# Modulation sums by a stationary block of ones in four column groups, with a copied row and one product to turn it

**Profile.** The page is one execution under the profiler, slowest core; times in us unless marked ns, Lnnn a source line. Parts: engine busy times, 40 slices in busy tenths (PEclk is TensorE's granted clock), DMA queues, the critical chain, the costliest instruction groups (busy, mean ns, idle before and its releaser), DMA issues.

```text
span 3223.7 us, 42317 instructions
## 1 busy us (share of the span) xinstructions
PE 3185.3 (99%) x15432; PEld 2627.2 (81%) x15432; DVE 2061.8 (64%) x2484; ACT 1482.1 (46%) x1838; POOL 491.1 (15%) x743
## 2 busy tenths in 40 slices
PE   8999999999998999999999999999999999999998
PEld 7888888888777888888988888888878877888886
DVE  6777775556886567777876464656666754445556
ACT  4444444444336444344445345544455554544443
POOL 1111116947660001111100000000000100000000
PEclk9999999999999999999999999999999999999999
DMA  7888885556442678888876565546866643665654
GB/s 244 279 275 277 280 256 196 196 189 196 144 152 85 198 232 277 279 279 276 274 261 215 188 189 178 180 136 177 165 150 190 189 131 98 176 197 182 210 182 150
DMA packets 317405, 655.37 MB, mean 203 GB/s; under 512 B 20872, under 2 KB 29328, under 8 KB 316608
## 3 DMA queue, kind: packets, MB, share of 16 engines
q1 hardware_dynamic: 290480, 555.91, 53.5%
q0 software_dynamic: 26768, 97.35, 12.5%
HBM read 647.93 MB, written 2.10 MB: 202 GB/s over the span
## 4 chain that ended last, share of the span: by engine, by line
PE 96%; DVE 2%; ACT 1%; issue 1%; POOL 0%; DMA 0%; SPq 0%; DVEq 0%; ACTq 0%; POOLq 0%
PE acc L276 24%; PE acc L278 24%; PE acc L277 24%; PE pst L972 2%; PE acc L974 2%; PE pst L974 2%; PE acc L972 2%; PE acc L973 2%; PE pst L973 2%; PE pst L2723 1%; PE pst L2705 1%; PE pst L2415 1%; PE pst L781 1%; PE pst L721 0%; DVE w_lo L244 0%
## 5 line engine op out<-in xcount | busy, mean ns | idle before, releaser
L244 DVE TENSOR_TENSOR w_lo<-w_raw,w_hi 128x1024 fp32r<-128x1024 f32 x1060 | 1318.1, 1247 | 957.6 <-ACT w_hi L237 948.5
L237 ACT ACTIVATE w_hi<-w_raw 128x1024 fp32r<-128x1024 f32 x1060 | 1120.9, 1059 | 1451.6 <-PE acc L278 1150.7
L276 PE MATMUL acc<-w_hi,act_hi 128*128 128x512 f32 (+1 forms) x3360 | 1325.6, 395 | 4.0 <-DVE w_lo L244 4.0
L278 PE MATMUL acc<-w_hi,act_lo 128*128 128x512 f32 (+1 forms) x3360 | 1304.4, 388 | 0.0
L277 PE MATMUL acc<-w_lo,act_hi 128*128 128x512 f32 (+1 forms) x3360 | 1302.7, 388 | 0.0
L276 PEld LDWEIGHTS acc<-w_hi,act_hi 128*128 128x128 f32 x3360 | 631.9, 188 | 132.1 <-issue 9.0
L278 PEld LDWEIGHTS acc<-w_hi,act_lo 128*128 128x128 f32 x3360 | 631.5, 188 | 129.7
L277 PEld LDWEIGHTS acc<-w_lo,act_hi 128*128 128x128 f32 x3360 | 632.4, 188 | 122.3 <-issue 0.5
L696 POOL DMA_DIRECT2D mod_ring<-in_w_mod x160 | 115.7, 723 | 956.5 <-DVE pst L712 704.4
L712 DVE SCALAR_TENSOR_TENSOR pst<-mod_ring,c_act,pst 128x512 f32<-128x512 f32 x280 | 210.7, 753 | 5.0
L972 PE MATMUL pst<-w_hi,g_hi 128*128 128x512 f32 x344 | 136.1, 396 | 0.0
(11 more groups left out here) (462 smaller groups left out, 2436.4 us busy)
## 6 DMA issues: line engine op xcount, KB each, us to landing
w_raw<-in_w_in SPq DMA_DIRECT2D x400, 512.0 KB, 3.7
w_raw<-in_ffn_w_down SPq DMA_DIRECT2D x168, 512.0 KB, 3.7
w_raw<-in_ffn_w_gate SPq DMA_DIRECT2D x160, 512.0 KB, 4.7
w_raw<-in_ffn_w_up SPq DMA_DIRECT2D x160, 512.0 KB, 4.8
mod_ring<-in_w_mod POOLq DMA_DIRECT2D x160, 512.0 KB, 5.2
w_raw<-in_w_out SPq DMA_DIRECT2D x64, 512.0 KB, 4.2
w_raw<-in_w_branch_a SPq DMA_DIRECT2D x32, 512.0 KB, 4.0
w_raw<-in_w_branch_b SPq DMA_DIRECT2D x32, 512.0 KB, 4.5
```

The lines of the kernel that those rows point to most:

```text
L237: act.activation(weight_tiles(s)[0], w_raw[:, s % SLOTS, :], ACT.Copy).then_inc(w_hi_done, 1)
L244: dve.tensor_tensor(lo, w_raw[:, s % SLOTS, :], hi.bitcast(F32), ALU.subtract).then_inc(w_lo_done, 1)
L276: pe.matmul(o, xh, wh, start=k == 0, stop=False)
L278: mm = pe.matmul(o, xl, wh, start=False, stop=k == 2 * nch - 1)
```

**Timings so far.**

| what | value |
|---|---|
| time, median of 3 runs | 3228.34 us (3228.19 to 3228.96) |
| the profiled execution's own time | 3225.86 us |
| its span | 3223.7 us |
| TensorE matmul (PE) busy | 3185.3 us, 99% |
| VectorE (DVE) busy | 2061.8 us, 64% |
| ScalarE (ACT) busy | 1482.1 us, 46% |
| PE's share of the chain that ended last | 96% |
| granted TensorE clock | 0.998 |

**Reference program.**

```python
# second block: c and c_ctx have 2048 numbers each, w_mod is 2048 x 6144
shift, scale, gate = split(silu(c) @ w_mod + b_mod, 3)
shift_c, scale_c, gate_c = split(silu(c_ctx) @ w_mod + b_mod, 3)
```

**Modification.** The four products that had mod_sum as weights and the column of ones moving now have 32 columns of ones as weights and mod_sum moving, each into its own group of 32 partitions. ScalarE copies the 128 x 128 result into mod_sum, and one more product, with every 32nd column of the identity moving, gives the four columns. The places of the turn, the copy and the add are new, and the last sum is made two chunks earlier.

```diff
-        MOD_SUM_AT, MOD_ADD_AT = 2, 3
+        MOD_SUM_AT, MOD_ROW_AT, MOD_TURN_AT, MOD_ADD_AT = 2, 3, 4, 5
@@ mod_sum_pe
             for t in range(4):
-                mm = pe.matmul(pst[:, 3, t:t + 1], mod_sum[:, t * P:(t + 1) * P], ones_col[:], start=True, stop=True)
+                mm = pe.matmul(pst[32 * t:32 * t + 32, 3, 0:P], ones_col[:].broadcast_to([P, 32]), mod_sum[:, t * P:(t + 1) * P], start=True, stop=True)
             mm.then_inc(mod_summed, 1)
+
+        def mod_row_act(act, p):
+            act.wait_ge(mod_summed, p * 2 + 1)
+            act.activation(mod_sum[:, 0:P], pst[:, 3, 0:P], ACT.Copy).then_inc(mod_copied, 1)
+
+        def mod_turn_pe(pe, p):
+
+            pe.wait_ge(mod_copied, p + 1)
+            pe.matmul(pst[:, 3, P:P + 4], mod_sum[:, 0:P], ident[:, 0:P:32], start=True, stop=True).then_inc(mod_summed, 1)
@@ mod_add_dve
-            dve.wait_ge(mod_summed, p + 1)
+            dve.wait_ge(mod_summed, p * 2 + 2)
-            dve.tensor_tensor(mod_col[:, t, v], pst[:, 3, 0:4], b_mod_col[:, t], ALU.add).then_inc(mod_added, 1)
+            dve.tensor_tensor(mod_col[:, t, v], pst[:, 3, P:P + 4], b_mod_col[:, t], ALU.add).then_inc(mod_added, 1)
@@ ffn_act
-                    split_ahead(act, s, 16, i, 16, LEAD, 8 + LEAD)
+                    for j in range(8):
+                        split_ahead(act, s, 16, i, 16, j + LEAD, j + LEAD + 1)
+                        if last is not None and j == MOD_ROW_AT:
+                            mod_row_act(act, last[0])
@@ ffn_pe
                     if done[0] == MOD_SUM_AT:
                         mod_sum_pe(pe, last[0])
+                    elif done[0] == MOD_TURN_AT:
+                        mod_turn_pe(pe, last[0])
@@ down_pe
-                    if not chained and q == 0 and j in (2, DOWN_CHUNKS - 3):
+                    if not chained and q == 0 and j in (2, DOWN_CHUNKS - 5):
                         mod_sum_pe(pe, N_MODS - 1 - int(j == 2))
+                    if not chained and q == 0 and j in (6, DOWN_CHUNKS - 2):
+                        mod_turn_pe(pe, N_MODS - 1 - int(j == 6))
@@ down_act
                     round_chunk(act, s1 + DOWN_CHUNKS * q + j)
+                    if not chained and q == 0 and j in (LEAD + 3, DOWN_CHUNKS):
+                        mod_row_act(act, N_MODS - 1 - int(j == LEAD + 3))
@@ down_dve
-                        if j == LEAD + 4:
+                        if j == LEAD + 6:
                             mod_add_dve(dve, (N_MODS - 2, MOD_BLOCK[-2], 0))
                         mod_pair_dve(dve, n_use, last_mod, MOD_LAST_AT.index(j))
-                    elif not chained and q == 0 and j == DOWN_CHUNKS + 1:
+                    elif not chained and q == 0 and j == DOWN_CHUNKS + LEAD - 1:
                         mod_add_dve(dve, last_mod)
                         mod_scale_dve(dve)
```

More of the change, by code:

```diff
@@ L199, in build @@
         mod_ready = [sem("mod_ready0"), sem("mod_ready1")]
-        mod_used, mod_summed, mod_added, mod_done = (sem("mod_" + n) for n in ("used", "summed", "added", "done"))
+        mod_used, mod_summed, mod_copied, mod_added, mod_done = (
+            sem("mod_" + n) for n in ("used", "summed", "copied", "added", "done"))
         cx_loaded, cx_ready, cx_turned, cx_hi, cx_lo = (
```

**Forecast.** TensorE was taken to bound the kernel, with 99% of the span. A gain of 0.8 us over 20 sums and one wait of 2.7 us made +1.9 us: 3230 us predicted, range 3225 to 3235.

**Effect.** The kernel now needs 0.92% more time.

The changed kernel takes 3257.88 us (3256.18 to 3259.22, four runs), the kernel before 3228.27 us in the same comparison (3226.07 to 3228.96): 29.6 us more, a ratio of 1.0092 with a 95% interval of 1.0078 to 1.0106. The forecast was 3230 us, 3225 to 3235. The profiled execution took 3256.18 us, its span is 3254.4 us.

What follows compares the result with a forecast made beforehand.

Steps and rivals of the forecast that it cites:

- TensorE's gain at 0.8 us: Over the run's 20 sums: new sum and turn cost 0.87 us against 0.91 before, 0.04 us less each.
- one wait at 2.7 us: At ffn2's down projection, second quarter: TensorE waits some 2.7 us, once, for the last sum's add, moved behind VectorE's rest chunk.
- fall into slack in the gate and up blocks: In the gate and up blocks, ScalarE's copies and the later adds were to cost TensorE nothing.
- The new sum: Eight passes in four overlapping column groups: 0.35 us plus 0.20 us at the re-entry, about 0.55 us.
- The turn: Two passes with full weights and few columns behind each sum: about 0.20 us, plus 0.12 us at its re-entry.
- The rival named in the forecast: The sum's four groups do not overlap: 0.8 us more per sum, kernel at about 3246 us; slower was given 0.11.

**Why the prediction was wrong.**

**The step that failed.** The forecast put TensorE's gain at 0.8 us and one wait at 2.7 us, and said that ScalarE's copies "fall into slack in the gate and up blocks". They do not, and that is the main cause of the slowdown. The copied row is the sum that ScalarE takes from bank 3 into mod_sum, and TensorE turns it with one more product behind its weight chunk 3 of a block. In ScalarE's program the copy stands behind the rounding of chunk 7. With a ring of four chunks that rounding may start only when TensorE has ended chunk 3. So each copy began a rounding (1.06 us) after the moment at which TensorE wanted its result, and TensorE stood still for 1.30 us in each of the 18 passes of the gate and up blocks, 23.8 us in the table of waits. The turn behind such a wait took 0.39 us, as its weight loads were no longer hidden under the product ahead of it, where one that found its row ready took 0.12 us: 18 x 0.27 = 4.9 us more. Together 28.7 us. With the copy moved one chunk earlier and nothing else, the changed kernel took 3228.94 us instead of 3257.88, 28.9 us less, and the excess over the kernel before fell from 29.6 us to 0.9 us. No rival in the forecast named this wait.

ScalarE was 46% busy over the run, and in the pass from 250 to 258 us it was idle for 1.66 us before that rounding. That slack was real and did not help: the idle time lay ahead of the rounding, in program order before the copy, while ScalarE waited for TensorE. The copy's input had been there for over 5 us, and still the copy began only behind the rounding: ScalarE ran its program in order here, and in such a program an idle gap is of use only to what stands ahead of the wait that makes the gap.

**The sum that held.** The forecast applied that very rule to the last add: it stands behind a rest (w_lo) of VectorE whose chunk can be rounded only after TensorE's last chunk of the down projection's first quarter, so TensorE would wait 2.7 us. The trace shows 2.5 us. What was missing is the clock behind it: the next ten products took 4.1 us instead of 2.3, at a granted clock of 0.58, 1.8 us more. Setting the last add back by two chunks, to where the kernel before had it, took off 4.9 us with the copy already early (3228.94 to 3224.04 us), 5.9 us with it late (3257.88 to 3251.98 us).

**The sum's own cost.** The new sum was put at 0.55 us from SSM products of the same form, and it measured 0.35 us plus 0.20 us for the longer first weight product behind it. The four groups overlap: in the trace the first four passes start within 0.03 us of each other and the next four 0.13 us later, where the passes of the old sum started 0.11 us apart. The Trainium skill, TensorEngine Tiling (Array Packing), Key Properties, says that different tiles can load and multiply in parallel and that a change of tiling mode drains TensorE. The trace agrees on the first by these starts. The 0.43 us instead of 0.23 for the full-array product behind them is in line with the second; but that product also took 0.35 us behind the old sum and 0.33 us behind the turn, both with full-width weights, so how much of the 0.20 us the change of mode makes is not shown. The turn was put at 0.20 us and 0.12 us behind it, and takes 0.12 and 0.10 us when its row is ready. The turn was the term of the form that was sized too high. A sum and its turn cost 0.77 us against 0.91 before, so the form itself saves 20 x 0.14 = 2.8 us by these rows, not 0.8 us; with the copy one chunk and the last add two chunks earlier the kernel took 3224.04 us, 4.0 us less than before (ratio 0.9990, interval 0.9981 to 0.9999).

**The account.** 23.8 + 4.9 for the late copies, 2.5 + 1.8 for the late add, less 2.8 for the cheaper form, make 30.2 us, near the 29.6 us measured. The rival named in the forecast, groups that do not overlap, would also have ended slower, but for a reason that the traces exclude.

**What to carry to other kernels.**

A handover between engines needs its place checked on both sides: write down for the producer's instruction which event of the consumer its predecessors in program order wait for, and see whether that event is later than, or the same as, the point where the consumer needs the result. Here both new waits came from that, and one constant, the place of ScalarE's copy, turned 29.6 us lost into 0.9 us. A wait repeated in a loop outweighs the saving in the instructions: look first at the table of waits of the busiest engine for rows that were not there before.

**What the runs showed of the hardware beyond that.**

The granted clock did not treat the two new waits alike. After each of the 18 waits of 1.3 us it stayed at 1.00 (2.4 GHz); behind the one wait of 2.5 us it was half (1.2 GHz) for most of 4.1 us, so that a wait of 2.5 us cost some 4.3 us. The Trainium skill, TensorE: Matmul & The Clock Gate, section "What's actually happening", has the gate at either of two rates; the products of 0.43 and 0.23 us agree.

The length of a wait does not settle it alone. All five kernels traced have a wait of 2.31 us for VectorE's row_max in the attention part. Behind it the clock fell to half in three of them (with the copy alone, the add alone and both moved) and stayed full in the kernel before and in the changed one. Behind a wait of 3.7 us near the start it stayed full in all five.

In the changed kernel the clock also fell behind a run of 16 short gate products without any wait (0.62 from 2268 to 2272 us, TensorE busy throughout); in the kernel before the same products were followed, but for the first, by products at the full rate. With the copy alone moved, five runs took 3226.3 to 3226.7 us and five 3231.2 to 3232.4. The profiled one is of the upper five and has five half-clock stretches (979 to 983, 1024 to 1031, 1676 to 1679, 2242 to 2246 and 2385 to 2389 us), where the trace of the kernel before has one, from 1028 to 1032 us. Four more of them, of some 3.3 us at half rate each, would be some 6 us by an estimate from these figures, and the two profiled runs are 6.3 us apart (3232.15 and 3225.86 us). No profile of the lower five is at hand, so that these stretches make the gap between the two groups is an inference.
